# Two transformer layers on one core: waits of the down product, sum of squares and output transposes rearranged

### What does this kernel compute?

```python
def rms_norm(x, g):
    xf = x.astype(jnp.float32)
    y = xf * lax.rsqrt(jnp.mean(xf * xf, axis=-1, keepdims=True) + EPS)
    return (y * g.astype(jnp.float32)).astype(x.dtype)

def swiglu(u, wg, wu, wd):
    return (jax.nn.silu(u @ wg) * (u @ wu)) @ wd          # d_ff = 2816

def ffn_sublayer(x, shift, scale, gate, g_pre, g_post, wg, wu, wd):
    y = swiglu(modulate(x, g_pre, shift, scale), wg, wu, wd)
    return x + FFN_RES * gate * rms_norm(y, g_post)
# the mixer likewise: h = h + mod[:, 5] * rms_norm(y, g[3])
```

### What does the change do?

`down` waits for the gated tiles one by one, in its first output tile. At eviction the square comes ahead of the copy; TensorE's wait for a free bank goes by the copy, now the second of the two. VectorE adds only seven squares; the eighth is summed by a second matmul with ones into the same bank. The output is turned by feature tile: each tile of `H` as soon as it is done; three banks are copied by ScalarE, the fourth by VectorE, and four transfers of half the size store them.

```diff
@@ SyncE, at the end
-            for t in range(LAT // P):
-                sp.wait_ge(out_copied, 2 * t + 2)
-                sp.dma_start(out[0, t * P:(t + 1) * P, :], Y_ffn[:, 2 * t:2 * t + 2, :].rearrange("p a b -> p (a b)"))\
-                    .then_inc(out_stored, 16)
-            sp.wait_ge(out_stored, 16 * (LAT // P))
+            for g in range(2):
+                for t in range(LAT // P):
+                    sp.wait_ge(out_copied[2 * t + g], 1)
+                    sp.dma_start(out[0, t * P:(t + 1) * P, g * 4 * P:(g + 1) * 4 * P], Y_ffn[:, 2 * t + g, :]).then_inc(out_stored, 16)
+            sp.wait_ge(out_stored, 32 * (LAT // P))
@@ ScalarE, post_tile
+                if t >= 2:
+                    act.wait_ge(post["ysq_added"], (KT - 1) * z + t - 1)
+                nc.scalar.activation(tmp_a[b][:, 0:T], bank[4 + b][:, 0:T], ACT.Square).then_inc(post["ysq_ready"], 1)
                 nc.scalar.activation(dst[:, t, 0:T], bank[4 + b][:, 0:T], ACT.Copy).then_inc(post["y_ready"], 1)
-                wait(act, post["ysq_added"], KT * z + t - 1)
-                nc.scalar.activation(tmp_a[b][:, 0:T], bank[4 + b][:, 0:T], ACT.Square).then_inc(post["ysq_ready"], 1)
@@ ScalarE, at the end
-            for t in range(LAT // P):
-                for g in range(2):
-                    act.wait_ge(out_turned, 2 * t + g + 1)
-                    nc.scalar.activation(Y_ffn[:, 2 * t + g, :], bank[2 * t + g][:], ACT.Copy).then_inc(out_copied, 1)
+            for n, (g, t) in enumerate(((0, 0), (0, 1), (1, 0))):
+                act.wait_ge(out_turned, n + 1)
+                nc.scalar.activation(Y_ffn[:, 2 * t + g, :], bank[2 * t + g][:], ACT.Copy).then_inc(out_copied[2 * t + g], 1)
@@ VectorE, add_squares
+                if t == KT - 1:
+                    return
@@ VectorE, at the end
+            dve.wait_ge(out_turned, 4)
+            nc.vector.tensor_copy(Y_ffn[:, 3, :], bank[3][:]).then_inc(out_copied[3], 1)
@@ TensorE, sum_squares
-                pe.wait_ge(post["ysq_added"], KT * z + KT)
-                nc.tensor.matmul(bank[7][:, 0:T], ones[:].to_broadcast([P, P]), sq_sum[:, 0:T], start=True, stop=True).then_inc(post["ss_done"], 1)
+                pe.wait_ge(post["ysq_added"], (KT - 1) * (z + 1))
+                nc.tensor.matmul(bank[7][:, 0:T], ones[:].to_broadcast([P, P]), sq_sum[:, 0:T], start=True, stop=False)
+                pe.wait_ge(post["ysq_ready"], KT * z + KT)
+                nc.tensor.matmul(bank[7][:, 0:T], ones[:].to_broadcast([P, P]), tmp_a[(KT - 1) % 2][:, 0:T], start=False, stop=True)\
+                    .then_inc(post["ss_done"], 1)
@@ TensorE, down
-                pe.wait_ge(gated["ht_ready"], FT * g + FT)
-                        wait(pe, post["ysq_ready"], KT * z + 2 * i + t - 1)
+                        wait(pe, post["y_ready"], KT * z + 2 * i + t - 1)
+                                if i + t == 0:
+                                    pe.wait_ge(gated["ht_ready"], FT * g + f + 1)
@@ TensorE, project_out
-                        wait(pe, post["ysq_ready"], KT * z + t - 1)
+                        wait(pe, post["y_ready"], KT * z + t - 1)
@@ TensorE, at the end
-            pe.wait_ge(post["h_added"], KT * 3 * DEPTH)
-            for t in range(LAT // P):
-                for g in range(2):
-                    for cc in range(4):
-                        last = nc.tensor.transpose(bank[2 * t + g][:, cc * P:(cc + 1) * P], H[:, 4 * g + cc, t * P:(t + 1) * P], ident[:])
-                    last.then_inc(out_turned, 1)
+            for g in range(2):
+                for cc in range(4):
+                    pe.wait_ge(post["h_added"], KT * (3 * DEPTH - 1) + 4 * g + cc + 1)
+                    for t in range(LAT // P):
+                        ins = nc.tensor.transpose(bank[2 * t + g][:, cc * P:(cc + 1) * P], H[:, 4 * g + cc, t * P:(t + 1) * P], ident[:])
+                        if cc == 3:
+                            ins.then_inc(out_turned, 1)
```

More of the change, by code:

```diff
@@ L255, in hybrid_block_kernel @@
         (c_loaded, x_loaded, ones_ready, eps_ready, rows_cleared, rows_loaded, c_silu, c_turned, c_ready, x_turned, x_copied,
-         rows_turned, vec_ready, out_turned, out_copied, out_stored, mix_cleared, mix_loaded) = (
+         rows_turned, vec_ready, out_turned, out_stored, mix_cleared, mix_loaded) = (
             sem(n) for n in ("c_loaded", "x_loaded", "ones_ready", "eps_ready", "rows_cleared", "rows_loaded", "c_silu",
                              "c_turned", "c_ready", "x_turned", "x_copied", "rows_turned", "vec_ready",
-                             "out_turned", "out_copied", "out_stored", "mix_cleared", "mix_loaded"))
+                             "out_turned", "out_stored", "mix_cleared", "mix_loaded"))
+        out_copied = [sem(f"out_copied{t}") for t in range(2 * LAT // P)]
         NORM = ("sq_ready", "sq_used", "rms_ready", "rstd_ready", "scaled", "moded", "uhi_ready", "u_ready")
@@ L1051, in add_squares @@
                 else:
-                    dve.wait_ge(post["ysq_added"], KT * z + t)
+                    dve.wait_ge(post["ysq_added"], (KT - 1) * z + t)
                     ins = nc.vector.tensor_tensor(sq_sum[:, 0:T], sq_sum[:, 0:T], tmp_a[b][:, 0:T], ALU.add)
```

### What does the profiler show before the change?

How to read it: one execution, slowest core, us unless ns; L and a number is a source line. 1 busy time by engine, 2 the same in 40 slices (tenths; PEclk the granted TensorE clock), 3 DMA queues, 4 the chain that set the end, 5 groups by cost and what they waited for, 6 DMA issues and landing times. The chain is left out here.

```text
span 2066.5 us, 24876 instructions
## 1 busy us (share of the span) xinstructions
PE 1891.9 (92%) x10077; PEld 1524.5 (74%) x10077; DVE 1144.1 (55%) x1667; ACT 757.2 (37%) x1100; POOL 243.7 (12%) x327
## 2 busy tenths in 40 slices
PE   4899999978998986999999969999999699879997
PEld 2688877855786664878878848787787388769996
DVE  1687732245756646777532268775222776765544
ACT  3423222235535434322222252322222555644433
POOL 4011110011631000111010001110000152000000
PEclk8899999998999898999999989999999899989998
DMA  8366654342322022566643316665234243035653
GB/s 289 90 186 193 180 154 152 98 104 44 79 57 67 11 62 61 163 188 179 183 148 108 110 42 184 182 192 155 70 98 111 62 100 84 12 102 164 184 161 105
DMA packets 366178, 254.00 MB, mean 123 GB/s; under 512 B 30578, under 2 KB 343244, under 8 KB 366064
## 3 DMA queue, kind: packets, MB, share of 16 engines
q1 hardware_dynamic: 345360, 182.97, 32.2%
q0 software_dynamic: 20704, 69.44, 10.5%
HBM read 251.30 MB, written 1.07 MB: 122 GB/s over the span
## 5 line engine op out<-in xcount | busy, mean ns | idle before, releaser
L322 PE MATMUL bank<-u_hi,w_hi 128*128 128x512 f32 (+2 forms) x1872 | 690.8, 369 | 47.1 <-DVE u_lo L981 38.2
L323 PE MATMUL bank<-u_lo,w_hi 128*128 128x512 f32 (+2 forms) x1872 | 682.2, 364 | 0.0
L324 PE MATMUL bank<-u_hi,w_lo 128*128 128x512 f32 (+2 forms) x1872 | 682.0, 364 | 0.0
L306 DVE TENSOR_TENSOR w_lo<-raw,w_hi 128x2048 fp32r<-128x2048 f32 (+2 forms) x182 | 373.0, 2049 | 267.8 <-ACT w_hi L298 267.6
L322 PEld LDWEIGHTS bank<-u_hi,w_hi 128*128 128x128 f32 (+1 forms) x1872 | 357.1, 191 | 131.1 <-issue 70.6
L324 PEld LDWEIGHTS bank<-u_hi,w_lo 128*128 128x128 f32 (+1 forms) x1872 | 356.6, 190 | 57.3 <-issue 1.1
L323 PEld LDWEIGHTS bank<-u_lo,w_hi 128*128 128x128 f32 (+1 forms) x1872 | 357.4, 191 | 54.0 <-issue 0.7
L298 ACT ACTIVATE w_hi<-raw 128x2048 fp32r<-128x2048 f32 (+2 forms) x182 | 311.6, 1712 | 172.5 <-PE bank L324 143.8
L322 PE MATMUL bank<-ht_hi,w_hi 128*128 128x512 f32 (+1 forms) x704 | 258.0, 367 | 8.7 <-DVE ht_lo L1037 8.3
L323 PE MATMUL bank<-ht_lo,w_hi 128*128 128x512 f32 (+1 forms) x704 | 256.7, 365 | 0.0
L324 PE MATMUL bank<-ht_hi,w_lo 128*128 128x512 f32 (+1 forms) x704 | 256.5, 364 | 0.0
(11 more groups left out here) (239 smaller groups left out, 1535.8 us busy)
## 6 DMA issues: line engine op xcount, KB each, us to landing
ada_slot<-in_ada_w_dram POOLq DMA_DIRECT2D x128, 512.0 KB, 4.6
raw<-in_ffn_wg_dram SPq DMA_DIRECT2D x88, 512.0 KB, 4.7
raw<-in_ffn_wu_dram SPq DMA_DIRECT2D x88, 512.0 KB, 6.1
raw<-in_ffn_wd_dram SPq DMA_DIRECT2D x64, 384.0 KB, 3.6
raw<-in_ffn_wd_dram SPq DMA_DIRECT2D x64, 320.0 KB, 4.1
raw<-in_w_in_dram SPq DMA_DIRECT2D x32, 512.0 KB, 4.2
ada_first<-in_ada_w_dram SPq DMA_DIRECT2D x4, 2048.0 KB, 21.0
raw<-in_w_in_dram SPq DMA_DIRECT2D x16, 256.0 KB, 4.4
```

The lines of the kernel that those rows point to most:

```text
L306: nc.vector.tensor_tensor(w_lo[s][:, 0:size], raw[s][:, 0:size], w_hi[s][:, 0:size].bitcast(F32), ALU.subtract).then_inc(lo_ready[s], 1)
L322: nc.tensor.matmul(acc, wh, xh, start=first, stop=False)
L323: nc.tensor.matmul(acc, wh, xl, start=False, stop=False)
L324: return nc.tensor.matmul(acc, wl, xh, start=False, stop=last)
```

### How long did it take before?

| what | value |
|---|---|
| time, median of 3 runs | 2053.55 us (2052.95 to 2056.22) |
| the profiled execution: its own time, its span | 2068.31 us, 2066.5 us |
| TensorE (PE) busy | 1891.9 us, 92% of the span |
| VectorE (DVE), ScalarE (ACT) busy | 1144.1 us (55%), 757.2 us (37%) |
| DMA | 254.00 MB, mean 123 GB/s |
| TensorE's granted clock, mean | 0.953 of full speed |
| last down product: table load on ScalarE, then the root | 2048.81 for 1.28 us, 2050.10 |
| output transfers: two, from issue to landing | 2.6 us each |

### What was expected?

The prediction took TensorE, busy for 92% of the span, to bound the kernel, so its idle time and the serial tail count. Its terms, 7.5 + 1.9 + 1.9 + 2.7 = 14 us, gave 2039.5 us, between 2035 and 2046.

### What happened to the run time?

The edit saved 1.0% of the run time.

| | before | after |
|---|---|---|
| median of 4 runs | 2054.89 us (2052.95 to 2056.75) | 2036.82 us (2033.41 to 2041.39) |
| ratio, 95% interval | | 0.9899 (0.9868 to 0.9929) |
| profiled execution: time, span | 2068.31, 2066.5 us | 2036.72, 2034.9 us |
| TensorE busy, mean granted clock | 1891.9 us, 0.953 | 1879.7 us, 0.965 |

The kernel is faster by 18.1 us in the medians, whose quotient is 0.9912; the ratio in the table, 0.9899, is not that quotient and stands for 20.8 us. The two profiled spans differ by 31.6 us, since the profiled execution of the kernel before was itself 13 us above its median; so a difference between the two traces has to be looked at before it is credited to the change.

What follows compares the result with a forecast made beforehand.

Steps and rivals of the forecast that it cites:

- The waits of the down product: Start of the four down products: waiting tile by tile wins 7.5 of the 8.3 us TensorE waited.
- the work ahead of the last tile in a wide product: Wide down products: about 7 us of TensorE work stands ahead of the last gated tile.
- The strongest way to the other side: TensorE resting less gets a lower clock; one per cent, 19 us, would give about 2058; slower given 0.04.
- The sums of squares: After each projection: 1.9 us saved at wide down products and 1.9 us at the mixer outputs.
- the three wide down products: Sum of squares there: the table load ends last, saving 0.65 us three times, 1.9 us.
- the last down product: Sum of squares there: the table load already ended last, so nothing is won.
- The two mixer outputs: Sums of squares there: addition and one copy's slot won, about 1.2 us at 512 columns, 0.7 at 256.
- The output: Kernel end: two transposes and one copy on each of two engines follow the last tile; 2.7 us won.

### Why the gain came where it was forecast and was larger

The forecast was 2039.5 us, 14 us of gain, between 2035 and 2046. The median of 2036.82 lies in that range, but the kernel before ran at 2054.89 in the same comparison, 18.1 us above it, and the ratio of 0.9899 (0.9868 to 0.9929) means a gain of 20.8 us, at least 14.6, and 2032.8 on the 2053.55 known ahead, under the range's low end. The main cause of the outcome is that TensorE no longer pauses at the start of the four down products. In a second set of runs the changed kernel took 2040.81 us, 17.9 less than the kernel before; with that one wait put back alone it took 2050.98 us, so 10.2 of the 17.9 us come from it.

**The waits of the down product: 7.5 us forecast. This is the step that failed, in its size.** The forecast took the pauses' own length, 8.3 us, less a little for the last, narrow product. It put at nothing, without a reason, what the clock does behind a pause. In three traces of kernels with the pause, 8 of 12 starts of a down product are followed by 3.4 us at 1.2 GHz (a granted clock of 0.83 over 10 us), which costs 1.7 us each where TensorE bounds the work; in the third feed-forward block the pause of 2.8 us and its half clock together made most of the 5.4 us that the block became shorter. In the narrow product, the fourth, the half clock behind the pause cost nothing that shows between these two traces: the pause of 1.8 us went and 1.8 us were won, as TensorE waits for split weights there instead, 1.6 us after against 0.2 before. With the wait kept and the pause filled with 8 to 14 matmuls that nobody reads, none of 4 starts has it, and the kernel took 2049.68 us against 2055.25 unfilled; the intervals of the two overlap, and in the traces the four blocks are 2.1 and 3.7 us shorter filled than unfilled. Between the traces of before and after the four feed-forward blocks became 12.3 us shorter, 2.0 of them by the sums of squares, so the waits gave 10.3 us there; put back, they cost 11.8 and 13.4 in two traces. One figure beside the sum was off as well and changed nothing: the work ahead of the last tile in a wide product is not about 7 us but about 14, by an estimate from 21 tiles of three matmuls that start 0.23 us apart in the trace.

The Trainium skill, "TensorE: Matmul & The Clock Gate", section "What's actually happening", says that TensorE's clock is set by how busy the engine has been of late and has two states, 1.2 and 2.4 GHz. These traces agree: pauses of 1.82 to 2.80 us are followed by the lower level in 8 of 12 cases, and filled ones in none of 4.

**The strongest way to the other side had its sign wrong.** It said that a TensorE that rests less would be granted a lower clock, at 19 us per cent. The opposite was seen: the mean granted clock rose from 0.953 to 0.965, partly through the removed pauses, partly through a half-clock stretch in the first mixer that also differs between executions of one kernel. The row that told this was in the trace before: the pause ahead of the third down product ended at 1477.1, and the 10 us from its start ran at 0.83.

**The sums of squares: 3.8 us forecast, 3.0 found in the traces.** At the three wide down products the table load became the last to end, as forecast, and 0.62, 0.76 and 0.64 us were won, against 0.65 each; at the last down product nothing, as forecast. The two mixer outputs gave 0.61 and 0.40 us instead of 1.2 and 0.7. There two tiles are evicted in a row, so the last square still stands behind a copy, and the matmul over seven squares still waits for VectorE and itself delays the one over the eighth. The timeline of the first mixer's end, before:

```profile
786.13 0.60 ACT L711 ACTIVATE Y_mix<-bank 128x512 f32<-128x512 f32 x1 [8.56 <-PE bank L324]
...
788.23 0.69 DVE L1053 TENSOR_TENSOR tmp_b<-tmp_b,tmp_a 128x512 f32<-128x512 f32 x1 [0.29 <-ACT tmp_a L713]
788.98 1.12 PE L1637 MATMUL bank<-tmp_b,ones 128*128 128x512 f32 x2 [2.88 <-DVE tmp_b L1053]
790.14 0.69 ACT L650 ACTIVATE rstd<-bank,eps_col 128x512 f32<-128x512 f32 x1 [1.94 <-PE bank L1637]
```

After, the last square ended at 769.10, yet its matmul starts only at 769.87, when the one before it lets go:

```profile
768.50 0.60 ACT L714 ACTIVATE tmp_a<-bank 128x512 f32<-128x512 f32 x1
768.90 1.13 PE L1643 MATMUL bank<-tmp_b,ones 128*128 128x512 f32 x2 [1.41 <-DVE tmp_b L1057]
...
769.87 1.02 PE L1645 MATMUL bank<-tmp_a,ones 128*128 128x512 f32 x2
770.92 0.69 ACT L651 ACTIVATE rstd<-bank,eps_col 128x512 f32<-128x512 f32 x1 [1.33 <-PE bank L1645]
```

With the squares put back alone the kernel took 2047.31 us against 2040.81. By the runs this part is thus worth 6.5 us, 2.7 more than forecast, and the cause of what goes beyond the 3.0 stays open. In the trace most of it lies in the first mixer, 319.99 us at a clock of 0.94 against 310.04 at 0.97; but that stretch also took 310.2 and 318.3 us in two executions of one kernel with the squares as changed. Whether this part of the change makes long half-clock stretches there rarer was not settled.

The Trainium skill, "ScalarE: Activation LUTs", section "What ACT_TABLE_LOAD costs", gives about 1283 ns for a table load, and a drain of about 1380 ns beside it for a switch of tables. The first agrees with the 1.28 us of the trace; the second is not seen behind the load here, where the root starts at 442.17, right as the load from 440.88 ends, so this chain is priced with the measured 1.28 us alone.

**The output: 2.7 us forecast, 3.1 found.** From the last reciprocal to the end it took 12.79 us against 15.90, the same 15.90 with the output put back alone. In the runs' times, 2039.93 us with it put back and 2040.81 without, so small a part is lost in the spread.

The parts found in the traces, 10.3 + 3.0 + 3.1 = 16.4 us, account for most of the 18.1 and 17.9 us by which the medians differ. The remaining 1.7 and 1.5 us are small beside the runs' spread of 8 to 12 us; of the 20.8 us that the ratio stands for, 4.4 stay open.

### What carries over to other kernels?

A pause of TensorE is to be priced with the clock that the rows grant behind it: read the granted clock of the 10 us that follow each wait, not only the wait's own length. Where a wait can't be removed, matmuls that nobody reads can keep the clock up; here the clock stayed up behind all four, worth 2.1 and 3.7 us in the blocks of two traces, while the wait stayed. Before a difference between two traces is explained, see whether the stage can be touched by the change at all, and what the same kernel shows there in a second trace.

### What did the hardware show that had not been expected?

A pause of only 1.8 us can be enough for half clock behind it, and needn't be: among three traces of kernels with the pause, the start of the first down product ran at 0.83 in one and 1.00 in two. The same kernel spent 310.2 us in its first mixer at a clock of 0.97 and 318.3 us at 0.94 in another execution, mainly by one half-clock stretch of some 20 us in place of 7, and took 59.3 or 65.7 us up to its first product. In all, runs of the unchanged kernel spread from 2052.95 to 2075.53 us, more than the whole gain of the change.
